# Attention over key tiles of a decoder step: the order of the four query tiles in a group

### What does this kernel compute?

```python
s = q @ k.T + bias[t5_bucket(t - pos)]        # causal: pos <= t
p = masked_softmax(s, pos <= t)
o += gate * (p @ v)                           # 64 numbers per head and row
```

### Which lines change?

`place_of` gives the tiles of every group in the order 3, 0, 2, 1 (512, 128, 384, 256 keys) and no longer 3, 2, 1, 0 (512, 384, 256, 128). The flag that closes the accumulation of a pair moves to the step that is now the last of the pair. No instruction is added or taken away.

```diff
@@ def place_of(step):
     n, r = divmod(step, 4)
-    return n // 2, n % 2, 3 - r
+    return n // 2, n % 2, (3, 0, 2, 1)[r]
@@ def weigh(s):
                         last = mm(pu[1][64 * f:64 * f + 64, o0:o0 + 128], kvt[:, j, col:col + 64],
                                   PTb[2 * (s % 2) + f][:, 128 * j:128 * j + 128], start=(br == 0 and i == 3 and j == 0),
-                                  stop=(br == 1 and i == 0))
+                                  stop=(br == 1 and i == 1 and j == 1))
```

### What does the profiler show before the change?

One profiled execution on the slowest core, in us unless ns is written; L12 is line 12 of the kernel. 1 busy time (PEld: TensorE's weight loads), 2 busy tenths in 40 slices (PEclk: granted clock), 3 DMA queues, 4 the chain that ended last, 5 costly groups with the idle time before them and its releaser, 6 DMA issues. The chain is left out here.

```text
span 1618.1 us, 32435 instructions
## 1 busy us (share of the span) xinstructions
PE 1510.3 (93%) x12225; PEld 1371.2 (85%) x12225; DVE 790.0 (49%) x1459; ACT 607.6 (38%) x1067; POOL 274.5 (17%) x272
## 2 busy tenths in 40 slices
PE   4899998999999999999988999987979999999996
PEld 3799996799999999889857855564949999999995
DVE  2534435666415664362132267655275663266624
ACT  3423333533323333253242366643354332233422
POOL 0011121011101112300002355521211110011120
PEclk9899999899999999989998999998999999999998
DMA  8523337333332333623963214633562333232321
GB/s 292 174 79 91 91 123 262 111 91 91 107 89 78 91 96 108 232 69 100 215 201 65 87 34 135 189 120 89 182 234 74 87 101 97 79 94 87 112 76 58
DMA packets 270471, 193.80 MB, mean 120 GB/s; under 512 B 32771, under 2 KB 236851, under 8 KB 270245
## 3 DMA queue, kind: packets, MB, share of 16 engines
q1 hardware_dynamic: 267761, 184.38, 38.0%
q10 hardware_dynamic: 2628, 8.33, 1.5%
HBM read 186.80 MB, written 10.45 MB: 122 GB/s over the span
## 5 line engine op out<-in xcount | busy, mean ns | idle before, releaser
L784 PE MATMUL pu<-h_hi,w_hi 128*128 128x260 f32 x2240 | 457.8, 286 | 20.6 <-DVE h_lo L1671 16.6
L784 PE MATMUL pu<-h_hi,w_lo 128*128 128x260 f32 x2240 | 455.1, 285 | 0.0
L784 PE MATMUL pu<-h_lo,w_hi 128*128 128x260 f32 x2240 | 454.8, 285 | 0.0
L784 PEld LDWEIGHTS pu<-h_hi,w_hi 128*128 128x128 f32 x2240 | 349.5, 191 | 26.4 <-issue 18.0
L784 PEld LDWEIGHTS pu<-h_hi,w_lo 128*128 128x128 f32 x2240 | 349.4, 191 | 0.0
L784 PEld LDWEIGHTS pu<-h_lo,w_hi 128*128 128x128 f32 x2240 | 348.8, 191 | 0.0
L1697 DVE TENSOR_TENSOR w_lo<-w_raw,w_hi 128x1024 fp32r<-128x1024 f32 (+1 forms) x164 | 215.6, 1315 | 246.5 <-ACT w_hi L1145 211.5
L1145 ACT ACTIVATE w_hi<-w_raw 128x1024 fp32r<-128x1024 f32 (+1 forms) x158 | 175.9, 1117 | 62.2 <-PE pu L784 62.2
L784 PE MATMUL pu<-act_hi,w_hi 128*128 128x260 f32 x832 | 167.8, 283 | 0.1
L784 PE MATMUL pu<-act_hi,w_lo 128*128 128x260 f32 x832 | 167.5, 283 | 0.0
L784 PE MATMUL pu<-act_lo,w_hi 128*128 128x260 f32 x832 | 167.3, 282 | 0.0
(11 more groups left out here) (313 smaller groups left out, 1636.4 us busy)
## 6 DMA issues: line engine op xcount, KB each, us to landing
w_raw<-in_ffn_w_up SPq DMA_DIRECT2D x88, 512.0 KB, 3.8
mw_z<-in_mod_w SPq DMA_DIRECT2D x14, 2048.0 KB, 13.1
w_raw<-in_ffn_w_down SPq DMA_DIRECT2D x32, 704.0 KB, 4.4
w_raw<-in_a_w_in SPq DMA_DIRECT2D x24, 512.0 KB, 3.7
mw_w<-in_mod_w SPq DMA_DIRECT2D x6, 2048.0 KB, 12.4
mw_h<-in_mod_w SPq DMA_DIRECT2D x4, 2048.0 KB, 11.0
w_raw<-in_w_kv SPq DMA_DIRECT2D x12, 512.0 KB, 3.7
w_raw<-in_a_w_out SPq DMA_DIRECT2D x8, 512.0 KB, 3.6
```

The costliest lines, as they stand in the source:

```text
L784: last = mm(pu[slot][:, PSO + HALF * c:PSO + HALF * (c + 1)], w[:, k, :], h[:, k, HALF * c:HALF * (c + 1)], start=(k == 0 and w is w_hi[s] ...
```

### How long did it take before?

| what | before |
|---|---|
| time, median of 3 runs | 1617.77 us (1617.53 to 1619.12) |
| the profiled execution: time / span | 1619.86 us / 1618.1 us |
| PE, PEld busy | 93%, 85% of the span |
| DVE, ACT, POOL busy | 49%, 38%, 17% |
| attention steps, 960 to 980 us: PE, DVE, ACT, POOL busy | 18.28, 13.61, 13.17, 11.05 of 20 us |
| granted TensorE clock in that stretch | 1.00 |
| weight matmuls with 260 columns (L784), share of the chain that ended last | 27% |

### What happened to the run time?

The kernel now needs 0.59% more time.

| | before | after |
|---|---|---|
| time, median of 5 runs | 1617.77 us | 1629.1 us |
| after / before | | 1.0059, 95% interval 1.0041 to 1.0076 |
| the profiled execution: time / span | 1619.86 / 1618.1 us | 1626.78 / 1625.0 us |
| attention steps, first scores (L979) to the first matmul behind them (L1019) | 919.22 to 1076.23, 157.01 us | 916.49 to 1083.47, 166.98 us |
| PE busy in 960 to 980 us | 18.28 us | 16.96 us |

One run of either kernel was disturbed (2416.86 and 3687.5 us) and is left out of the ratio; the medians are of all five, and without it they would be 1617.65 and 1627.94 us, 10.3 us apart.

What follows compares the result with a forecast made beforehand. In the attention steps the longer of ACT's ring and PE's own work sets each flip-to-flip time: 10.19 us a group, 0.70 us more, 11.2 us in 16 groups. Forecast 1629 us, range 1622 to 1634 us.

Steps and rivals of the forecast that it cites:

- The time between flips as the longer of two chains: Attention steps: each flip-to-flip time is the longer of ACT's and PE's times; 10.19 us a group against 9.49 before.
- ACT's ring: Flip, ACT's two exponentials, copy of the flipped tile, next flip: 2.98 us for 512 keys, 2.52 for 384, 2.07 for 256.
- PE's own work: PE's flip, weighing of the step before and scores of the next: 2.03, 2.24, 1.77, 2.45 us behind 512, 128, 384, 256.
- the ring of 512 keys: From the flip of 512 keys through two exponentials and copy to the next flip: 2.98 us, against 2.03 us of PE work.
- The number of groups: Attention steps: 16 groups, each 0.70 us longer, make 11.2 us.
- That all of it reaches the end: What follows the attention steps waits for the last pair, so all 11.2 us reach the end.
- The way to the other side: Small tile behind the large lets ACT catch up; stops of 0.67 and 0.19 us vanish: 13.8 us less, 1604 us; faster 0.07.

### Why was the prediction right?

The main cause of the measured 1629.1 against 1617.77 us: the new order puts the least PE work behind the tile whose copy comes last. A tile has 512, 384, 256 or 128 keys; PE scores it, "flips" (transposes) it and later "weighs" it, which is the product with the values. PE may not flip a tile before ACT has copied the flipped tile ahead of it, and in ACT's round that copy stands behind two exponentials. From the flip of 512 keys to the next flip this takes 2.98 us, in the old order as in the new one and in two more that were tried. In the order 512, 128, 384, 256 PE has only 2.10 us of its own work in that time (2.03 us were forecast) and stands still for 0.88 us, and behind 384 it stands still for another 0.65 us. Before, the stops were 0.67 and 0.19 us. The kernel with the new order and ACT's copy moved ahead of the exponentials took 1604.89 us, with no stop for that copy, so it is the place of the copy that turns the order into time.

- **The time between flips as the longer of two chains.** The forecast took the longer of ACT's ring (flip, two exponentials, copy, next flip) and of PE's own work (the flip, the weighing of the tile before, the scores of the tile after) for each of the four tiles, 2.98, 2.24, 2.52 and 2.45 us, 10.19 us a group. Measured: 2.98, 2.23, 2.52 and 2.42 us, 10.15 us. The same sum, made for two orders that were tried afterwards, gave 9.53 us for 512, 128, 256, 384 and 10.1 us for 512, 256, 384, 128; measured were 9.50 and 10.15 us.
- **One link of the ring was left out, without harm to the sum.** The forecast let the ring of 512 keys go from the flip straight to the exponentials and named the bias only for 384 keys. In the trace the first exponential waits for DVE's bias, which ends 0.79 us behind the start of the flip of 512 keys; with ACT's copy put first, that copy, which does wait for the flip, began 0.70 us behind it. The forecast read the 2.98 us from flip to flip in the trace of before, and the scores for that bias stand right ahead of the flip on PE in every order, so the length held.
- **The number of groups.** The forecast took 16 times 0.70 us, 11.2 us. There are 16 flips of 512 keys but 15 intervals between them, in which the profiled pair gained 9.84 us (0.66 us each); the filling before the first flip got 0.18 us shorter and the draining behind the last one 0.31 us longer, 9.97 us in all. So the sum was about 1.2 us too large. That it meets the 11.3 us between the medians almost exactly is luck: the four runs of the changed kernel behind the ratio lie between 1624.84 and 1630.14 us, and the ratio 1.0059 is 9.5 us, with an interval of 6.6 to 12.3 us.
- **That all of it reaches the end.** What follows the attention waits for its last pair: from the first matmul behind the attention to the end it was 541.87 us before and 541.53 us after. Apart from that 0.34 us nothing was given back.
- **The way to the other side** (1604 us), a small tile behind the large one that lets ACT catch up, did not come about. ACT does get through the small tile quickly, but PE never waits at that point: behind 128 keys PE's own work, 2.23 us, is the longer, so the time that ACT saves there is not used. The gap that costs lies one step earlier. That 128 stands behind 512 is not in itself the harm: with the order 512, 128, 256, 384 the kernel took 1617.76 us beside 1616.09 us for the kernel before, and with 512, 256, 384, 128, where they are apart, 1631.36 us.

The notes known as the Trainium skill say in "Perfetto Trace Analysis", section "Optimization Strategy", that the same gap repeating on the engine that should be saturated can mean that there is too little SBUF or PSUM for the next tile. The trace agrees in part: the gaps of 0.88 and 0.65 us recur in every group, and the flip does wait for a PSUM buffer that holds one step. But no buffer had to be added: with the copy ahead of the exponentials, and the same buffers, the gap for the copy was gone (8.53 us a group in the old order).

### What carries over to other kernels?

In a skewed pipeline of unequal steps, write down for each step both times between two events of the busiest engine, the ring over the other engines and the engine's own work with its neighbours; a good order puts the most own work behind the longest ring. Before reordering the steps, look at the order within a round of the engine that is waited for: what frees a buffer of the busiest engine may be worth putting first there. Here that alone, in the old order, took the kernel from 1616.09 to 1601.74 us, 14 us faster.

### What did the runs show of the hardware?

Between the end of ACT's copy and the start of the flip that waits for it there are 0.14 to 0.15 us in every case looked at (967.79 to 967.94 us after, 968.19 to 968.34 us before, both behind 512 keys; 972.55 to 972.69 us after, behind 384), so a ring over two engines costs more here than the sum of its rows. "Perfetto Trace Analysis" in the Trainium skill, section "Per-instruction lifecycle: what the profiler-reported window actually captures", says that the propagation of semaphores falls outside the reported window. The trace agrees as far as it goes: the 0.14 to 0.15 us lie between the two rows, but no run shows what they are made of.

The times of one kernel scatter by some 5 us from run to run. The kernel before ran between 1614.71 and 1619.93 us in 13 runs beside the four other kernels, with a mean granted clock of 0.973 in the fastest and 0.969 in the slowest, and the order 512, 256, 384, 128 ran between 1626.66 us (0.972) and 1633.0 us (0.968). The mean clock does not explain all of it: the order 512, 128, 256, 384 shows 0.972 in its fastest (1615.56 us) and in its slowest run (1620.44 us). Part of the scatter lies outside the attention steps. In the six profiled executions, one of each kernel, these steps began between 914.77 and 919.22 us and what follows them took 539.6 to 541.9 us, though none of the edits changes code there.

In the attention steps the clock was 1.00 in every window looked at from 940 to 1080 us, also where PE was busy for only 16.96 of 20 us. Only while the steps start up was it lower: from 920 to 930 us it was 0.66 before, with PE busy for 8.00 of 10 us, and 0.76 after, with 8.44 of 10 us.
